# RMS norm before each projection: tokens scaled by VectorE and transposed by TensorE's transpose, in place of a product with diag(rstd)

## What was changed

VectorE multiplies each 512-column chunk of the tokens by rstd into y, two chunks to a block, where it made one 128x128 diagonal. TensorE transposes the tiles of y against the constant identity, and waits for each chunk and not for a block's diagonal. For the memory the scaling is in place. The wait for the constants at the start moves from VectorE to TensorE. The tile diag is gone.

```diff
-            def norm_diag(name, t):
+            def norm_scaled(name, t, src=None):
                 k = POW_COL[f"{name}.{t}"]
                 dve.wait_ge(rstd_ready, pow_at(f"{name}.{t}") + 1)
-                nc.vector.tensor_scalar(diag[:, t, :], ident, rstd[:, k], None, ALU.mult)\
-                    .then_inc(sem("diag_ready"), 1)
+                for c in (2 * t, 2 * t + 1):
+                    nc.vector.tensor_scalar(chunk(y, c), chunk(xn if src is None else src, c), rstd[:, k], None,
+                                            ALU.mult).then_inc(sem("xs_ready"), 1)
...
                 update(2)
-                norm_diag(NORMS[n][1], 0)
+                norm_scaled(NORMS[n][1], 0)
                 update(3)
...
                     if c == 2 and n < 8:
-                        norm_diag(name, 0)
+                        norm_scaled(name, 0)
...
-            dve.wait_ge(sem("cst_first_in"), 16)
-            norm_diag("x0", 0)
-            norm_diag("x0", 1)
+            norm_scaled("x0", 0)
+            norm_scaled("x0", 1)
...
-            norm_diag("mem", 0)
-            norm_diag("mem", 1)
+            norm_scaled("mem", 0, y)
+            norm_scaled("mem", 1, y)
...
                 for t in range(NT):
-                    pe.wait_ge(sem("diag_ready"), 2 * n + t + 1)
                     for kt in range(KT):
+                        if kt % 4 == 0:
+                            pe.wait_ge(sem("xs_ready"), 4 * n + 2 * t + kt // 4 + 1)
                         c = S * (kt % 2) + P * t
-                        ins = nc.tensor.matmul(o[kt // 2][:, c:c + P], src[:, t, P * kt:P * kt + P], diag[:, t, :],
-                                               start=True, stop=True)
+                        ins = nc.tensor.transpose(o[kt // 2][:, c:c + P], y[:, t, P * kt:P * kt + P], ident)
                         if t == NT - 1 and kt % 2:
                             ins.then_inc(sem("norm_tr"), 1)
...
+            pe.wait_ge(sem("cst_first_in"), 16)
             norm_transposes(0)
```

More of the change, by code:

```diff
@@ L140, in build @@
         small = sb(ctx, "small", [P, 64])
-        diag = sb(ctx, "diag", [P, NT, P])
         def const(name):
@@ L847, in norm_rest @@
                 norm_mean(n, name, 1)
-                norm_diag(name, 1)
+                norm_scaled(name, 1)
                 norm_lo(n, xTh, xTl)
@@ L1517, in keep_clock, with norm_transposes @@
                     nc.tensor.matmul(bank_[:], ident, cst[:, 0:512], start=True, stop=True)
-            def norm_transposes(n, src=None):
-                src = xn if src is None else src
+            def norm_transposes(n):
                 o = norm_banks(n)
@@ L1608, in _ @@
             rotate(0, "rot64", qraw, "_a")
-            norm_transposes(1, y)
+            norm_transposes(1)
             unit(u0 + 6, columns)
```

## The program it belongs to

```python
def rmsnorm(x, g):
    xf = x.astype(jnp.float32)
    y = xf * lax.rsqrt(jnp.mean(xf * xf, axis=-1, keepdims=True) + EPS)
    return (y * g.astype(jnp.float32)).astype(x.dtype)

h = rmsnorm(x, g_mix_pre);   proj = h @ w_in          # norm 0; norm 1 is mem
x = x + rmsnorm(mix, g_mix_post)                      # post norm
hq = rmsnorm(x, g_x_pre);    xq = hq @ w_xq           # norm 2
hf = rmsnorm(x, g_ffn_pre)                            # norm 3
...
h = rmsnorm_2(x, norm_mix_g[layer])                   # norms 4 and 6
x = x + mix
h = rmsnorm_2(x, norm_ffn_g[layer])                   # norms 5 and 7
```

## Where the time went without the edit

| | |
|---|---|
| time, median of 3 | 1153.03 us (1152.92 to 1154.46) |
| span of the profiled execution | 1154.5 us |
| TensorE matmul busy | 1115.1 us (97%), 7892 instructions |
| TensorE weight load busy | 1028.4 us (89%) |
| VectorE busy | 628.2 us (54%), 831 instructions |
| ScalarE busy | 498.7 us (43%), 627 instructions |
| chain that ended last | PE 92%, DVE 3%, ACT 2%, POOL 1%, issue 1%, DMA 1% |
| norm transposes on that chain (PE D L1530) | 1% (0.8% by the chain's own line) |

### Profiler output for the unedited kernel

One profiled execution on the slowest core, in us unless ns is written; L12 is line 12 of the kernel. 1 busy time (PEld: TensorE's weight loads), 2 busy tenths in 40 slices (PEclk: granted clock), 3 DMA queues, 4 the chain that ended last, 5 costly groups with the idle time before them and its releaser, 6 DMA issues.

```text
span 1154.5 us, 18870 instructions
## 1 busy us (share of the span) xinstructions
PE 1115.1 (97%) x7892; PEld 1028.4 (89%) x7892; DVE 628.2 (54%) x831; ACT 498.7 (43%) x627; POOL 33.2 (3%) x47
## 2 busy tenths in 40 slices
PE   6999899999999999999999999999999999999997
PEld 6999779789999879988779999888999979999986
DVE  6765565355455445676565545436467575545532
ACT  5645454354444335554354444334432145444431
POOL 0100110000000010000010000000000010000000
PEclk9999989999999999899999999999999999999999
DMA  8833425244545546422135453654543233454530
GB/s 314 316 129 122 146 92 190 102 160 151 215 148 216 185 146 241 155 106 106 37 110 216 149 216 147 219 182 163 184 147 110 74 145 144 151 215 150 215 110 37
DMA packets 26718, 183.58 MB, mean 159 GB/s; under 512 B 3008, under 2 KB 3152, under 8 KB 5408
## 3 DMA queue, kind: packets, MB, share of 16 engines
q1 hardware_dynamic: 24912, 175.47, 42.2%
q0 software_dynamic: 1744, 7.20, 1.8%
HBM read 181.61 MB, written 1.05 MB: 158 GB/s over the span
## 4 chain that ended last, share of the span: by engine, by line
PE 92%; DVE 3%; ACT 2%; POOL 1%; issue 1%; DMA 1%; SPq 0%; POOLq 0%; DVEq 0%
PE G L1457 21%; PE G L1458 20%; PE G L1459 20%; PE D L1457 6%; PE D L1458 6%; PE D L1459 6%; PE D L1968 2%; PE D L1827 1%; POOL s_rstd L339 1%; PE D L1530 1%; DMA s_raw<-in_stream 1%; PE D L1855 1%; PE T L1840 1%; ACT s_y L422 1%; PE D L1719 0%
## 5 line engine op out<-in xcount | busy, mean ns | idle before, releaser
L811 DVE TENSOR_TENSOR s_wlo<-s_raw,s_whi 128x2048 fp32r<-128x2048 f32 (+1 forms) x165 | 371.7, 2275 | 180.2 <-ACT s_whi L411 180.0
L1457 PE MATMUL G<-s_xTh,s_whi 128*128 128x256 f32 x1448 | 413.1, 285 | 3.1 <-DVE s_xTl L840 3.0
L1458 PE MATMUL G<-s_xTl,s_whi 128*128 128x256 f32 x1448 | 410.6, 284 | 0.0
L1459 PE MATMUL G<-s_xTh,s_wlo 128*128 128x256 f32 x1448 | 410.4, 283 | 0.0
L411 ACT ACTIVATE s_whi<-s_raw 128x2048 fp32r<-128x2048 f32 (+1 forms) x165 | 312.7, 1904 | 217.1 <-PE G L1459 111.7
L1457 PEld LDWEIGHTS G<-s_xTh,s_whi 128*128 128x128 f32 x1448 | 278.1, 192 | 5.2 <-issue 5.1
L1458 PEld LDWEIGHTS G<-s_xTl,s_whi 128*128 128x128 f32 x1448 | 278.2, 192 | 1.1 <-issue 1.0
L1459 PEld LDWEIGHTS G<-s_xTh,s_wlo 128*128 128x128 f32 x1448 | 278.1, 192 | 0.1
L929 DVE TENSOR_TENSOR s_hb<-G,s_sg 128x512 f32<-128x512 f32 x33 | 22.8, 692 | 188.0 <-PE G L1459 150.1
L1458 PE MATMUL D<-s_wlo,s_hTh 128*128 128x512 f32 x264 | 104.3, 395 | 0.0
L1459 PE MATMUL D<-s_whi,s_hTl 128*128 128x512 f32 x264 | 104.3, 395 | 0.0
(11 more groups left out here) (309 smaller groups left out, 1138.5 us busy)
## 6 DMA issues: line engine op xcount, KB each, us to landing
s_raw<-in_stream SPq DMA_DIRECT2D x165, 1024.0 KB, 5.0
s_gb<-in_rows POOLq DMA_DIRECT2D x4, 512.0 KB, 4.2
s_xn<-in_x SPq DMA_DIRECT2D x2, 512.0 KB, 4.1
s_y<-in_mem POOLq DMA_DIRECT2D x1, 1024.0 KB, 10.9
s_w<-in_cmpw POOLq DMA_DIRECT2D x1, 1024.0 KB, 7.2
out<-s_y SPq DMA_DIRECT2D x4, 256.0 KB, 2.0
s_poolm<-in_poolm POOLq DMA_DIRECT2D x1, 768.0 KB, 13.0
s_retd<-in_retm POOLq DMA_DIRECT2D x1, 768.0 KB, 5.2
```

Source lines behind the costliest of these rows:

```text
L811: nc.vector.tensor_tensor(wlo[:, u % RING, 0:n], raw[:, u % RING, 0:n], whi[:, u % RING, 0:n], ALU.subtract).then_inc(lo_ready, 1)
L1457: nc.tensor.matmul(out_, sh, mh, start=start, stop=False)
L1458: nc.tensor.matmul(out_, sh, ml, start=False, stop=False)
L1459: return nc.tensor.matmul(out_, sl, mh, start=False, stop=stop)
```

## Expected

TensorE was taken to bound the kernel, at 92% of the chain that ended last. Adding 3.3 us at norms 3 to 7 and saving 1.8 us at the memory gave +1.5 us: 1154.3 us, range 1151.4 to 1157.0.

## Measured

Change in run time: +1.2%.

The changed kernel takes 1166.75 us (median of 4 runs, 1165.48 to 1167.52) against 1152.97 us (median of 4, 1152.73 to 1154.46): ratio 1.0116, 95% interval 1.0104 to 1.0129, so 13.8 us or 1.2% slower. The profiled execution spans 1165.7 us. The mean granted clock of TensorE over the span fell from 0.991 to 0.976 of its upper level.

A forecast was written before the change was run, and what follows sets the result against it.

The forecast's parts named there:

- The prediction's sum: Whole kernel: 3.3 us added less 1.8 us saved, +1.5 us, no change that matters.
- 3.3 us for VectorE: Norms 3 to 7: VectorE's longer scaling, less two TensorE passes, costs 0.66 us each, 3.3 us together.
- 1.8 us saved: Before the memory projection: 32 passes took 3.57 us, 0.112 us a pass, so about 1.8 us is saved.
- A diagonal product runs as two passes, a transpose as one: At the norms' TensorE work: 16 tiles stand as 32 instructions, while 48 transposes stand as 48.
- A 512-column scaling takes about 485 ns: VectorE at the norms: an estimate from smaller widths; a block needs two, 0.97 us against 0.29.
- The last update or add of xn comes 0.68 us later at each of five norms: Norms 3 to 7: the first block's scaling stands on VectorE before xn's last update or add, 0.68 us each.
- the second block's first half 0.20 us later: Norms 3 to 7: scaling the second block's first half adds 0.20 us each.
- two passes fewer give 0.22 us back: Norms other than the memory's: only passes before the second block's first two tiles count; two fewer save 0.22 us each.
- Norm 0 waits for the weights anyway: At norm 0, the start: the wait for the weights hides the change, so no cost was counted.
- At norm 2 the passes run at 0.24 us, so half of their time comes back: Norm 2, at 162 us: half of 1.94 us comes back and cancels its added 0.88 us.
- The clock as a rival: Behind six norms: TensorE at a lower clock loses some 0.5 us more each, 1157.0 us; slower overall had chance 0.30.

## Looking back

### Why the prediction was wrong

**The main cause.** The change is 13.8 us slower because the norms' TensorE work was halved: with one pass (one instruction) a tile instead of two, TensorE did too little between the end of one projection and the start of the next, its granted clock fell to the lower level (1.2 GHz), and the first unit of the next projection ran at half rate until it came back. Behind norm 7, for example, TensorE was busy 1.83 us in the 5 us from 963 to 968 us, where the kernel before was busy 4.02 us in the matching 5 us; the clock fell between 966 and 967, and it was at 1.00 again from 974 on. In the first 6 us of the first unit behind norms 2 to 7 the changed kernel finished 39, 30, 39, 30, 38 and 30 passes against 50 each time. At the 0.12 us a pass of the kernel before (6 us over 50) the 94 passes that are missing are worth 11.3 us. At the start 24 passes against 43 in 5 us add 19 x 0.116 = 2.2 us: 13.5 us lost to the clock, an estimate from these counts, beside 2.4 us for VectorE and 1.8 us won at the memory's norm; that makes 14.1 us where 13.8 were measured. Issuing every transpose twice, for nothing, brought 1166.75 down to 1156.5 us with the first units at 50 passes again; so did ordinary products with the identity in their place (1157.0 us); and products of constants in idle time at norms 2 to 7 alone, with the single transposes kept, 1158.1 us.

**The step that failed.** The prediction's sum took TensorE's passes off the path as if nothing else hung on them, and put what that does to the clock at nothing: 3.3 us for VectorE, 1.8 us saved, 1.5 us in all. The clock stood only as a rival, at 0.5 us for each of six norms. The runs showed 1.3 to 2.4 us at each of norms 2 to 7, and 2.2 us at the start, where the prediction expected no change.

**The other suspect, VectorE's longer scaling, is the smaller part.** With the scaling and two-pass products the kernel took 1157.0 us against 1153.2 us, ratio 1.0025 (1.0012 to 1.0037): some 3 to 4 us, and no first unit at half rate. With the diagonal's timing and single transposes, rstd left out, it took 1161.0 us: 7.9 us with no longer scaling (6.5 by the ratio). The two make 11.7 us by themselves; together 13.8 us. Part of what is over is visible: behind norms 6 and 7 the single transposes alone kept the clock (50 passes), and lost it only with the longer scaling in front.

**Step by step.**

- *A diagonal product runs as two passes, a transpose as one; 1.8 us are saved before the memory's projection.* Right: 3.57 us became 1.75 us, on the chain in both.
- *A 512-column scaling takes about 485 ns.* Right: 483 ns (the step as read, 65 ns for 128 columns, makes 481).
- *The last update or add of xn comes 0.68 us later at each of five norms, the second block's first half 0.20 us later, and two passes fewer give 0.22 us back; 3.3 us in all.* Near in the sum, not at each norm. From the start of the last pass before the norm to the first pass of the next unit it took 9.83, 9.76, 6.02, 5.95 and 6.04 us at norms 3 to 7, where it took 9.07, 9.00, 5.72, 5.73 and 5.73 us: 0.76 us more at norms 3 and 4, 0.2 to 0.3 us at norms 5 to 7, 2.4 us in all against 3.3. At norms 3 and 4 nothing came back for the two passes fewer, since the first pair of tiles took 0.70 us against 0.73: the clock was already low. At norm 7 the last add began 0.81 us after the sum's last pass had started, where it began 0.43 us after it, so it came 0.38 us later and not 0.68; the chunk before the first pair took 0.50 us where the diagonal took 0.30, and the pair 0.45 us where it took 0.73. The kernel with the longer scaling alone and two-pass products, which do not give the 0.22 us back, was 3.8 us slower by the medians, 2.9 us by the ratio.
- *Norm 0 waits for the weights anyway.* Wrong: the weights came at the same time, but the first unit ran 24 passes where it ran 43 in 5 us, and the memory's norm began 2.33 us later (53.86 against 51.53 us). With each transpose issued twice it was 43 passes again. Missing here was not the start of the unit but its speed.
- *At norm 2 the passes run at 0.24 us, so half of their time comes back.* The wait did cancel: 9.81 us from the last pass before the norm to the first unit, against 9.92. But the first unit then ran 39 passes where it ran 50, 1.3 us. The row was read for its price alone. A pass of 0.24 us where others took 0.112 is the lower clock (granted 0.50 from 164.72 to 166.66 us), in the kernel before, at a norm: it showed how near the other norms stood to the same loss. So did the kernel's text: at norms 2 to 4 the kernel before issues products of constants ahead of the transposes, from a helper named keep_clock. The changed kernel kept them, and they were not enough.
- *The clock as a rival, some 0.5 us more at six norms, 1157.0 us.* The mechanism was right, and its size was 2.6 to 4.8 times too small: 1.3 to 2.4 us at each of norms 2 to 7 by the passes counted. A first unit at half rate for most of 6 us, on the engine that makes up 92% of the chain, is 20 passes or 2.4 us.

The granted clock in these traces is at one of two levels, 0.5 or 1.0 of 2.4 GHz, and values between come from a window that holds both. The Trainium skill, "TensorE: Matmul & The Clock Gate", part "What's actually happening", says the same, that the array's clock is 1.2 GHz unless recent activity has released it to 2.4 GHz; this trace agrees, with 30 passes against 50 in windows at 0.55 and 1.00. Its part 4, "PE-mode transpose", says that transposes do not count as busy the way products do. Here that did not hold: with all 16 tiles of a norm transposed twice the first units had 50 passes at a clock of 1.00, as with products, and 1156.5 us against 1157.0 us. The measurement decides.

The two traces differ by less than the medians, 11.2 us of span against 13.8 us, and most of that lies in the kernel before. Its profiled execution is a long one: it spans 1154.5 us, where an execution at its median of 1153.16 us spans 1151.4 us. Between norms 4 and 5 it took 3.2 us longer than the changed kernel for the same 742 passes (115.98 us from 471.88, granted clock 0.96, against 112.82 us from 479.17, clock 0.98); it stood at 0.50 from 480.7 to 487.5 us and again from 562.6 to 566.0 us. In each of the other five traces that stretch is shorter than in this one, by 1.5 to 3.1 us, whichever operation TensorE ran in the norms; so it looks like a trait of that one execution and not a gain of the change, though no second trace of the kernel before shows it.

What is not settled: why norms 2, 4 and 6 lost less (39, 39 and 38 passes) than norms 3, 5 and 7 (30 each), and why norms 6 and 7 kept the clock with single transposes and the shorter scaling while norms 2 to 5 did not.

### What to carry to other kernels

Before taking work off TensorE in a place where it waits for other engines, read its granted clock there and count the passes of what follows: work that seems wasted may be what keeps the next projection at full rate. If the work goes, put work back into the idle time, off the path; here that was worth 8.6 us of a 13.8 us loss. A row whose passes ran at twice their usual time was here a clock at its lower level (0.24 us a pass against 0.112, clock 0.50), and a warning for every similar place, not only a price for that one.

### What the runs showed of the hardware that was not expected

- An f32 128x128 transpose is one pass where an f32 product of the same shape is two: 16 tiles in 1.75 us against 3.57 us, 0.109 and 0.223 us a tile, both at the full clock.
- In these norms transposes held the clock as products did, pass for pass: 50 passes at 1.00 in the first units behind norms 3 to 7 with either.
- At the very start of the changed kernel the granted clock's record reads 1.00 while TensorE does 24 passes in 5 us, against 43 in the kernel before; the record alone would have hidden that loss, the count shows it.
